# The last hidden block of each SwiGLU turned by DMA instead of TensorE, three slabs loaded ahead, and four orders beside it

## The diff under test

The eleventh unit's product goes by blocks and transfers as the ten others do, and `turned`, `last_hi` and `last_lo` are gone. Between the tenth unit's transfer and the eleventh's, the queue loads the first three slabs of the next stage. TensorE does token block 1 of the ninth output slab before token block 0 of the last one. Beside it: the last output slab of the kernel goes in three column parts, with a last norm to suit; the convolution's mean adds its channel groups in the order 0, 1, 2, 3; ScalarE in mix1 splits up to slab 6 instead of 7 at one place; VectorE in mix0 leaves the split of slab b + 11 to the following norm.

```diff
@@ SyncE
-                    to_turn(d + TURNS)
+                    to_turn(d + STEPS - 1)
+                    if k + 1 < len(stages):
+                        first_loads(k + 1)
+                    to_turn(d + STEPS)
@@ ScalarE
-                    for t in range(TT):
-                        gate_rows(t, n, r + s, f + s, ACT.Silu, scaled=late)
-                    last_hi(e // STEPS + 1)
+                    gate_rows(0, n, r + s, f + s, ACT.Silu, scaled=late)
+                    split_to(n + 5)
+                    gate_rows(1, n, r + s, f + s, ACT.Silu, scaled=late)
                     split_to(n + 6)
+                    hidden_hi(2, None, d + STEPS)
...
-                            split_to(b + (4, 7, 8, 9)[2 * j + t])
+                            split_to(b + (4, 6, 8, 9)[2 * j + t])
@@ VectorE
                     for t in range(TT):
                         product_rows(t, g + 2 * s, scaled=late)
-                    last_lo(e + s)
+                        to_blocks(t, f + s)
                     split_to(n + 6)
+                    hidden_lo(2, e + s)
...
-                        split_to(b + (9, 11)[j])
+                        split_to(b + (9, 10)[j])
...
+            def last_final():
+
+                last, done = len(stages), 4 * (len(stages) - 1) + 2
+                for h in range(2):
+                    dve.wait_ge(half_out, h + 1)
+                    xh = xres[:, 1, h * HALF:(h + 1) * HALF]
+                    dve.scalar_tensor_tensor(out=xh, in0=acc[1][h][:, :], scalar=0.5, in1=xh, op0=ALU.mult,
+                                             op1=ALU.add).then_inc(x_ready, 1)
+                dve.wait_ge(slab_used, base[last])
+                dve.wait_ge(x_ready, done + 2)
+                xh = xres[:, 1, HALF + T:]
+                dve.scalar_tensor_tensor(out=xh, in0=ga[:, 0, :], scalar=0.5, in1=xh, op0=ALU.mult,
+                                         op1=ALU.add).then_inc(x_ready, 1)
...
@@ GpSimd
+            def last_root():
...
+                pool.tensor_tensor(ms_eps[:, 1:2], ms_sum[:, 1:2], ms_last[:, :], ALU.add).then_inc(ms_part, 1)
+                pool.wait_ge(ms_part, 4)
+                pool.tensor_tensor(rstd[:, 1:2], ms_eps[:, 1:2], minus_half[:, 1:2], ALU.pow)\
+                    .then_inc(rstd_ready, 1)
@@ TensorE
+            def last_out(n, tile):
+
+                tok = slice(P, 2 * P)
+                for lo, hi in ((0, HALF), (HALF, HALF + T), (HALF + T, D)):
+                    own = hi == D
+                    bank = ga[:, 0, :] if own else acc[1][lo // HALF][:, 0:hi - lo]
+                    for c in range(2):
+                        o = slice(c * D + lo, c * D + hi)
+                        mm = three(bank, act_hi[:, tile + c, tok], act_lo[:, tile + c, tok],
+                                   w_hi[:, n % RING, o], w_lo[:, n % RING, o], own and c == 0, c == 1)
+                    if hi < D:
+                        mm.then_inc(half_out, 1)
+                return mm
...
                     slab_out(out8, 0, 0, False, False)
-                    pe.wait_ge(ga_free, f + STEPS)
-                    pe.wait_ge(ub_free, f + STEPS)
...
-                    turned()
                     slab_ready(out8 + 1)
                     pe.wait_ge(h_done, e + STEPS - 1)
                     slab_out(out8 + 1, 0, 2, False, False)
+                    slab_out(out8, 1, 0, False, False).then_inc(slab_used, 1)
                     slab_ready(out8 + 2)
                     pe.wait_ge(h_done, e + STEPS)
                     slab_out(out8 + 2, 0, 4, False, True).then_inc(first_out, 1)
-                    slab_out(out8, 1, 0, False, False).then_inc(slab_used, 1)
                     slab_out(out8 + 1, 1, 2, False, False).then_inc(slab_used, 1)
                     if k + 1 < len(stages):
                         slab_out(out8 + 2, 1, 4, False, True, lambda h: transposes(k + 1, 0, (h,))).then_inc(slab_used, 1)
                     else:
-                        slab_out(out8 + 2, 1, 4, False, True, half=half_out).then_inc(slab_used, 1)
+                        last_out(out8 + 2, 4).then_inc(slab_used, 1)
...
+                    pe.wait_ge(ga_free, f + 4)
+                    mean(2)
                     pe.wait_ge(added, PAIRS + 1)
-                    mean(3)
-                    pe.wait_ge(ga_free, f + 4)
-                    mean(2).then_inc(mean_full, 1)
+                    mean(3).then_inc(mean_full, 1)
```

More of the change, by code:

```diff
@@ L107, in hybrid_trunk @@
         ms = sb("ms", [P, TT, 2])
+        ms_last = sb("ms_last", [P, 1])
+        ms_sum = sb("ms_sum", [P, 2])
+        eps_tile = sb("eps_tile", [P, 1])
         ms_eps = sb("ms_eps", [P, TT])
@@ L184, in gain_count @@
             return 16 * (k // 2 + k % 2)
-        TURNS = STEPS - 1
         Q = 32
@@ L233, in hybrid_trunk @@
         turn_landed = sem("turn_landed")
-        hidden_full = sem("hidden_full")
         ga_free = sem("ga_free")
@@ L271, in hybrid_trunk @@
         half_out = sem("half_out")
+        ms_part = sem("ms_part")
         gained = sem("gained")
@@ L354, in load_quarters, with first_loads @@
                             .then_inc(landed, 16)
+            gate, a_in = POOL_CH + CONV_CH, POOL_CH
+            def first_loads(k):
+                kind, w_in = stages[k][0:2]
+                for j in range(2):
+                    if kind == "ffn":
+                        load_rows(base[k] + j, w_in, j, pair(0, FF))
+                    elif kind == "mix0":
+                        load_rows(base[k] + j, ab_w_in[0], j, pair(gate, a_in - gate))
+                    else:
+                        load_rows(base[k] + j, sgu_w_in[0], j, pair(D, WIDTH))
+                if kind == "ffn":
+                    load_rows(base[k] + 2, w_in, 0, pair(WIDTH, FF))
+                elif kind == "mix0":
+                    load_in(base[k] + 2, ab_w_in[0], gate + WIDTH)
+                else:
+                    load_rows(base[k] + 2, sgu_w_in[0], 0, pair(D + WIDE, WIDTH))
             for k, (kind, w_in, w_out, _) in enumerate(stages):
-                b, d = base[k], ffn0[k] // STEPS * TURNS
+                b, d = base[k], ffn0[k]
                 if kind == "ffn":
@@ L365, in _ @@
                         load_quarters(1, w_in, 1, pair(0, FF))
[L366 to L371, removed]
+                        load_rows(b + 2, w_in, 0, pair(WIDTH, FF))
+                    elif stages[k - 1][0] != "ffn":
+                        first_loads(k)
+                    load_rows(b + 3, w_in, 1, pair(WIDTH, FF))
                     def turn(i, run):
@@ L410, in _ @@
                         load_out(n + s - STEPS + 5, w_out, slice(2 * s, 2 * s + 2))
-                    to_turn(d + TURNS)
+                    to_turn(d + STEPS - 1)
+                    if k + 1 < len(stages):
+                        first_loads(k + 1)
+                    to_turn(d + STEPS)
                 elif kind == "mix0":
[L413 to L417, removed]
+                    load_in(b + 3, ab_w_in[0], a_in + WIDTH)
                     for j in range(2):
@@ L422, in _ @@
                 else:
-                    for j in range(2):
-                        for a in range(2):
-                            load_rows(b + 2 * j + a, sgu_w_in[0], a, pair(D + j * WIDE, WIDTH))
+                    load_rows(b + 3, sgu_w_in[0], 1, pair(D + WIDE, WIDTH))
                     for j in range(4):
@@ L495, in root @@
                     .then_inc(rstd_ready, 1)
-            for k in range(len(stages) + 1):
-                for t in range(TT):
-                    root(t, t + 1)
+            def last_root():
+                done = 4 * len(stages) + 2
+                pool.memset(eps_tile[:, :], EPS).then_inc(ms_part, 1)
+                pool.wait_ge(ms_part, 1)
+                pool.wait_ge(ms_ready, done + 1)
+                pool.tensor_tensor(ms_sum[:, 0:1], ms[:, 1, 0:1], eps_tile[:, :], ALU.add).then_inc(ms_part, 1)
+                pool.wait_ge(ms_part, 2)
+                pool.wait_ge(ms_ready, done + 2)
+                pool.tensor_tensor(ms_sum[:, 1:2], ms_sum[:, 0:1], ms[:, 1, 1:2], ALU.add).then_inc(ms_part, 1)
+                pool.wait_ge(ms_part, 3)
+                pool.wait_ge(ms_ready, done + 3)
+                pool.tensor_tensor(ms_eps[:, 1:2], ms_sum[:, 1:2], ms_last[:, :], ALU.add).then_inc(ms_part, 1)
+                pool.wait_ge(ms_part, 4)
+                pool.tensor_tensor(rstd[:, 1:2], ms_eps[:, 1:2], minus_half[:, 1:2], ALU.pow)\
+                    .then_inc(rstd_ready, 1)
+            for k in range(len(stages) + 1):
+                root(0, 1)
+                if k < len(stages):
+                    root(1, 2)
+                else:
+                    last_root()
                 if k == 0:
@@ L631, in final @@
                 last = len(stages)
-                for h in range(2):
+                parts = [(0, HALF, ms[:, t, 0:1]), (HALF, D, ms[:, t, 1:2])]
+                if t:
```

(59 more changed lines are left out.)

## The computation

```python
def swiglu_ffn(x, w_in, w_out):
    gate, up = jnp.split(x @ w_in, 2, axis=-1)
    return (jax.nn.silu(gate) * up) @ w_out
...
    for i in range(DEPTH):
        x = x + 0.5 * swiglu_ffn(rms_norm(x, ffn1_norm[i]), ffn1_w_in[i], ffn1_w_out[i])
        xn = rms_norm(x, mix_norm[i])
        x = x + y      # y: pooling and convolution mixer (i = 0), gating unit (i = 1)
        x = x + 0.5 * swiglu_ffn(rms_norm(x, ffn2_norm[i]), ffn2_w_in[i], ffn2_w_out[i])
    return rms_norm(x, final_norm)
```

## The kernel as it stood

| what | value |
|---|---|
| median of 3 runs | 892.02 us (891.74 to 892.18) |
| the profiled execution | 891.81 us, span 890.1 us |
| PE busy | 881.5 us (99%), 4120 matmuls |
| DVE busy | 567.3 us (64%) |
| ACT busy | 421.7 us (47%) |
| POOL busy | 59.4 us (7%) |
| chain that ended last | PE 93%, DVE 2%, issue 2%, ACT 1%, POOL 1%, DMA 1% |
| longest waits of PE | 1.2 us (start), 0.6 us (DVE xs L904), 0.2 us (ACT xs L825), 0.2 us (POOL xs L522) |
| granted TensorE clock | 0.998 |

### One profiled run, no edit

How to read it: one execution, slowest core, us unless ns; L and a number is a source line. 1 busy time by engine, 2 the same in 40 slices (tenths; PEclk the granted TensorE clock), 3 DMA queues, 4 the chain that set the end, 5 groups by cost and what they waited for, 6 DMA issues and landing times.

```text
span 890.1 us, 11329 instructions
## 1 busy us (share of the span) xinstructions
PE 881.5 (99%) x4120; PEld 736.5 (83%) x4120; DVE 567.3 (64%) x596; ACT 421.7 (47%) x469; POOL 59.4 (7%) x62
## 2 busy tenths in 40 slices
PE   9999999999999999999999999999999999999997
PEld 8888888889888888888888888888899888888885
DVE  5875565578966856556477556465778657656643
ACT  7643443358845545344345344343663445434432
POOL 1000000408700000000000000000010000000000
PEclk9999999999999999999999999999999999999999
DMA  8987566545154966776639756746475358675721
GB/s 286 296 271 236 182 218 238 178 142 210 51 189 142 301 219 199 235 240 219 213 102 297 253 174 224 231 166 198 159 280 167 117 184 283 225 230 165 243 87 48
DMA packets 149933, 180.18 MB, mean 202 GB/s; under 512 B 7885, under 2 KB 134377, under 8 KB 149896
## 3 DMA queue, kind: packets, MB, share of 16 engines
q1 hardware_dynamic: 149880, 179.67, 61.8%
q10 hardware_dynamic: 16, 0.00, 0.0%
HBM read 168.11 MB, written 1.05 MB: 190 GB/s over the span
## 4 chain that ended last, share of the span: by engine, by line
PE 93%; DVE 2%; issue 2%; ACT 1%; POOL 1%; DMA 1%; POOLq 0%; SPq 0%; ACTq 0%
PE ga L1245 10%; PE ga L1247 10%; PE ga L1246 10%; PE ub L1245 10%; PE ub L1247 10%; PE ub L1246 10%; PE acc L1245 10%; PE acc L1247 10%; PE acc L1246 10%; PE tp L1307 1%; POOL xs L519 1%; DVE w_lo L854 1%; PE ga L1431 1%; DMA raw<-in_sgu_w_in_dram 1%; PE tp L1613 0%
## 5 line engine op out<-in xcount | busy, mean ns | idle before, releaser
L854 DVE TENSOR_TENSOR w_lo<-raw,w_hi 128x2048 fp32r<-128x2048 f32 x147 | 333.5, 2292 | 73.0 <-ACT w_hi L548 72.9
L548 ACT ACTIVATE w_hi<-raw 128x2048 fp32r<-128x2048 f32 x151 | 284.4, 1907 | 24.8 <-DMA raw<-in_ffn_w_in_dram 15.8
L1245 PE MATMUL acc<-w_hi,act_hi 128*128 128x512 f32 x416 | 163.9, 394 | 0.0
L1247 PE MATMUL acc<-w_hi,act_lo 128*128 128x512 f32 x416 | 162.1, 390 | 0.0
L1246 PE MATMUL acc<-w_lo,act_hi 128*128 128x512 f32 x416 | 161.9, 389 | 0.0
L1245 PE MATMUL ga<-w_hi,xn_hi 128*128 128x512 f32 x384 | 150.7, 393 | 0.0
L1247 PE MATMUL ga<-w_hi,xn_lo 128*128 128x512 f32 x384 | 149.6, 390 | 0.0
L1245 PE MATMUL ub<-w_hi,xn_hi 128*128 128x512 f32 x384 | 149.5, 389 | 0.0
L1247 PE MATMUL ub<-w_hi,xn_lo 128*128 128x512 f32 x384 | 149.5, 389 | 0.0
L1246 PE MATMUL ga<-w_lo,xn_hi 128*128 128x512 f32 x384 | 149.4, 389 | 0.0
L1246 PE MATMUL ub<-w_lo,xn_hi 128*128 128x512 f32 x384 | 149.4, 389 | 0.0
(11 more groups left out here) (160 smaller groups left out, 654.7 us busy)
## 6 DMA issues: line engine op xcount, KB each, us to landing
raw<-in_ffn_w_in_dram SPq DMA_DIRECT2D x172, 512.0 KB, 5.0
raw<-in_ffn_w_out_dram SPq DMA_DIRECT2D x88, 512.0 KB, 4.1
xs<-xs SPq DMA_DIRECT2D x160, 64.0 KB, 2.1
raw<-in_sgu_w_in_dram SPq DMA_DIRECT2D x16, 512.0 KB, 5.4
raw<-in_ab_w_in_dram SPq DMA_DIRECT2D x12, 512.0 KB, 5.0
raw<-in_ab_w_out_dram SPq DMA_DIRECT2D x8, 512.0 KB, 3.6
raw<-in_sgu_w_out_dram SPq DMA_DIRECT2D x8, 512.0 KB, 5.4
raw<-in_ffn_w_in_dram SPq DMA_DIRECT2D x8, 256.0 KB, 5.6
```

The lines of the kernel that those rows point to most:

```text
L548: act.activation(w_hi[:, n % RING, :], raw[:, n % RAW, :], ACT.Copy).then_inc(hi_split, 1)
L854: dve.tensor_tensor(w_lo[:, n % RING, :], raw[:, n % RAW, :], w_hi[:, n % RING, :].bitcast(F32), ALU.subtract).then_inc(lo_split, 1)
L1245: pe.matmul(dst, s_hi, m_hi, start=start, stop=False)
L1247: return pe.matmul(dst, s_lo, m_hi, start=False, stop=stop)
```

## Measured

The kernel needs nearly the same time, 0.20% more.

The kernel after takes 893.35 us (median of 20 runs, 892.38 to 894.24), the kernel before 891.67 us in the same set (20 runs, 890.89 to 892.52): ratio 1.0020, 95% interval 1.0014 to 1.0025, so 1.7 us slower. The profiled execution took 893.54 us, its span is 891.8 us.

The account below looks back on a forecast made before the run. TensorE, busy for 99% of the span, was taken to set the end. Terms of +1.7, +0.3, -0.45, -0.5 and -0.1 summed to about +0.9 us, giving 892.9 us, range 890.8 to 894.6 us.

Parts of the forecast that it names:

- TensorE sets the end, so its work and its new waits are the sum: Whole kernel: TensorE is busy for 99% of the span and waits almost nowhere; only its work and new waits count.
- Four transposes, 0.45 us, go in four stages: Between TensorE's output matmuls in four ffn stages: four transposes of about 0.45 us are lost in each, 1.8 us.
- A wait of 1.05 us for `xn_lo` behind three ffn stages, net 0.55 us each, 1.7 in all: TensorE at the next unit: due near 190.8, `norm_lo` with its slab split ends at 191.8; +1.7 us over three stages.
- Behind mix0 the 0.57 us wait goes and the same split appears: +0.3 us, and the mean's order -0.1: After mix0: no wait for normed rows, but a split lands before `norm_lo`, +0.3 us; the mean's order, -0.1 us.
- The last ffn -0.45 and the narrower final part -0.5 us: Kernel's end: last ffn has no next unit, -0.45 us; 256-column final part shortens the residual and square, -0.5 us.
- The transferred block is in time: Eleventh unit's block: about 7 us of transposing, transfer and two splits against 8.2 us of matmuls, so in time.
- The early loads feed nobody who waits: Slabs of the next stage loaded ahead of the eleventh block's transfer: nobody who waits is fed by them; no term.
- The way to the other side that was named: Norm's split not met behind `first_out`, waits of about 1 us vanish: 889.2 us; faster by over 0.2% had 0.13.

## Afterwards

### Why the prediction was right in direction, and what it under-sized

The main cause of the measured outcome: the eleventh block's product goes by transfer and is ready some 7.3 us after its unit (173.8 to 181.07 in stage 0), so 12 output matmuls (2.7 us) were moved ahead of the signal that the first 128 tokens are summed; the norm behind it holds a slab split of 2.3 us before the low part of the normed rows (`xn_lo`), and TensorE, which hardly waited before, waits 1.0 us for that at three boundaries. A fourth wait of 1.0 us, behind the pooling and convolution mixer, comes from a slab split that was moved into the norm there and takes the place of one of 0.6 us. Moving those 12 matmuls alone, in the kernel before, cost 3.6 us (891.74 to 895.29 us); moving the split behind the norm, in the kernel after, took 3.5 us away (893.35 to 889.88 us).

- **TensorE sets the end, so its work and its new waits are the sum.** Right. The shifts between the two traces, TensorE's own work and its waits, add up to the 1.7 us of the span, with 0.23 us of it from the opening.
- **Four transposes, 0.45 us, go in four stages.** Right: 0.49, 0.44 and 0.46 us in three of them. The last stage and the end of the kernel together are 0.7 us shorter; with the new final part but the old transposes they are 0.2 us shorter, which leaves 0.5 us for the transposes.
- **A wait of 1.05 us for `xn_lo` behind three ffn stages, net 0.55 us each, 1.7 in all.** The mechanism was right: VectorE's split stands between the later signal and `xn_lo`. The term was mis-sized: the boundaries grew by 1.28, 1.25 and 1.28 us, net 0.8 each, 2.4 in all. In stage 0 TensorE's next matmul was due at 190.99 and `xn_lo` ended at 192.04, 1.05 us later, as forecast (the forecast's own two ends, 190.8 and 191.8, give 1.0, which its net of 0.55 goes by). But the forecast let TensorE start at the end of VectorE's record. The chain shows 0.14 us between that end (192.05) and TensorE's start (192.19), and the matmul behind the first one starts after 0.30 us, not 0.23. The profile's own figure for the idle time, 1.02, 1.00 and 1.00 us, is counted otherwise, from the modelled end of the record before (191.16) to the start; that it is so near 1.05 is chance. The Trainium skill says why an end is not yet a release ("Perfetto Trace Analysis", section "Per-engine timelines"): the profiler closes a VectorE record when the write is acknowledged, and the semaphore's update still has to spread to the other engines. The trace agrees with a delay there, of 0.14 us.
- **Behind mix0 the 0.57 us wait goes and the same split appears: +0.3 us, and the mean's order -0.1.** Right in the mechanism of both; the sizes missed in opposite directions. The normed rows no longer late gave -0.73 and the new wait +1.18, together +0.45 instead of +0.3, and the mean's order gave -0.25 instead of -0.1: the sum of +0.20 us fits by luck. Putting the split back at the end of mix0, beside the other split moved away, removed the wait for `xn_lo` there and brought the 0.57 us back.
- **The last ffn -0.45 and the narrower final part -0.5 us.** The first term was right, the second too large: from the last stage's first unit to the end of the span the gain is 0.7 us, 0.5 of it from the transposes and 0.2 from the final part. The last norm's sum now takes two additions on GpSimd (0.49 and 0.19 us) behind the narrower residual and squares.
- **The transferred block is in time.** Right: in stage 0 its last part (`act_lo`) is written by 181.07, TensorE wants it at 181.92, and no wait for it is in the profile. With the 12 matmuls back behind the signal it was 1.7 to 1.9 us late in each of four stages (898.40 us).
- **The early loads feed nobody who waits.** Right for the third slab: loaded behind the transfer instead, the kernel took 893.45 us. The first two were not tried the other way: ScalarE splits them before it takes the block, so behind the transfer they would wait for each other.
- **Left out of the sum:** the gating-unit mixer (mix1), which ran 0.46 us shorter with a wait of 0.24 us for ScalarE gone, and 0.23 us that the opening lost. The first has two possible causes: ScalarE's new split order there made it 0.47 us shorter in the kernel before, where no wait stands ahead of it; and the 12 matmuls moved alone, with the old split order, made it 0.42 us shorter, with a wait of 1.0 us ahead of it. So it can't be put to the split order alone. The opening's shift differs from kernel to kernel without an edit there, so it is not put down to the change.

The misses partly cancel: +0.7 us at the three boundaries, +0.3 at the end of the kernel and +0.2 in the opening against -0.5 in mix1 turn the forecast of +0.9 us into the measured +1.7. The ratio of 1.0020 lies on the border between "within 0.2%", which had a chance of 0.66, and "slower by over 0.2%", which had 0.21.

The way to the other side that was named, the norm's split not met behind the signal and a time of 889.2 us, did not come by itself; it is nearly what the kernel with the split moved behind the norm reached, 889.88 us. There the three boundaries were 3.8 us shorter than in the kernel after and mix1 0.67 us longer, with a wait of 0.45 us for ScalarE.

What stays open: what stands beside the main change (the final part, the mean's order, the two split orders in the mixers) took, alone in the kernel before, 891.70 against 891.74 us. The trace has 0.6 us for it; the times, with their interval of 0.8 us either way, don't show it. Open too is why mix1 runs longer when the split leaves the norm ahead of it.

### What to carry to other kernels

When a signal to a helper engine is moved later, walk that engine's instruction order from the signal to the next thing the bottleneck engine needs: filler work that was free while the helper had slack (here a 2.3 us split) becomes a wait when the slack is smaller than it. A saving of bottleneck work (four transposes, 0.45 us) has to be weighed against the latency of its replacement (7.3 us), and every reordering that hides the latency spends slack elsewhere. Count a new wait from when the next matmul was due to the helper's end, and add the hand-over (here 0.14 us) and the slow restart (0.07 us). The idle time that the profile shows is less than what the wait costs, here by 0.2 to 0.3 us. And a wait can hide a later one: what its removal gives is less than its size if the engine then meets the next wait (here 3.5 us of 3.8).

### What the runs showed of the hardware that was not expected

The first 128x512 matmul after each wait of TensorE has a record of 0.47 us instead of 0.39, and the next one starts 0.30 us behind it instead of 0.23. It shows in every trace here that has such a wait. It isn't a matter of waiting alone: the same stands behind every four 128x128 transposes, where TensorE did not wait, as here in the kernel before:

```profile
188.98 0.60 PE L1307 MATMUL tp<-ident,xs 128*128 128x128 f32 x4
189.33 0.48 PE L1245 MATMUL acc<-w_hi,act_hi 128*128 128x512 f32 x1
189.65 0.39 PE L1246 MATMUL acc<-w_lo,act_hi 128*128 128x512 f32 x1
```

Four transfers of 64 KB take 2.5 us to issue from one queue, 0.62 us each. The four together are more than one of them takes from issue to landing (2.1 us in the median). Whether two 512 KB loads were issued 6.3 us ahead of them or not changed ScalarE's start on the turned block in stage 0 by less than 0.1 us (179.72 against 179.68).
